# All products with own rows in plain float32 on two column halves of TensorE; 16 more slots for loaded weights

### Which function is being tuned?

```python
h = x
h = h + hybrid_mixer(rmsnorm(h))        # below
h = h + memory_cross_attention(rmsnorm(h), mem)   # 4 heads of 128
h = h + (silu(xn @ w_gate) * (xn @ w_up)) @ w_down   # xn = rmsnorm(h), 2816 hidden
return rmsnorm(h)

# hybrid_mixer: xn @ w_in gives c_q (384), c_kv (256), k_rope (32), q_f, k_f, v_f (512 each), f_logit (8)
# latent family: q = rmsnorm(c_q) @ w_uq, k and v = rmsnorm(c_kv) @ w_ukv, rotated part of 32, 8 heads of 64
# forgetting family: q_f, k_f, v_f, scores plus the difference of cumulated log sigmoid(f_logit)
# both causal softmax attentions; merged = concat(rmsnorm(o_mla), rmsnorm(o_fox)) @ w_out
```

### What does the change do?

1. `direct(n)` now holds for every own product. One function `own_chunk` serves them all: chunk c on column half c % 2, in plain float32, from the loaded slot. Split are only `ckvf`, `vf`, `kf`, `uk`, `uv`, `mk`, `mv`: 56 pieces instead of 154. Their high half is ACT's, their low half DVE's; GpSimd makes none.
2. The gains that were multiplied into the weights of `cq`, `qf` and `uq` go into the own rows: `x_own` is the sum of the two parts times the gain (GpSimd), `cq_t` and `mixed_t` get theirs from DVE as they leave PSUM. `mo_t` and `ff_t` are copied once by ACT.
3. PV makes only the two 64 x 64 blocks that are wanted, one on each column half.
4. The late slots are 32 instead of 16, of the freed split buffers, of `vm`, `vf`'s and `kf`'s regions and others.
5. A split or direct piece is planned at most 14 pieces ahead of the product (direct ones 8 before, split ones by free slots alone).

```diff
 def direct(n):
-    return PIECES[n][0][-1].isdigit()
+    return PIECES[n][0] not in ("ckvf", "vf", "kf", "uk", "uv", "mk", "mv")
...
-AHEAD = 8
+AHEAD = 14
...
-        elif step == ("PV", MLA, PAIRS - 1):
-            free += range(SPLIT, SPLIT + SPLIT_M)
-        elif step == ("take", "vf"):
-            free += range(SPLIT + SPLIT_M, SPLIT + SPLIT_M + SPLIT_X)
-        while n < NP and (last is not None and n < last + AHEAD if direct(n) else allowed and free):
+        while n < NP and n < (-1 if last is None else last) + AHEAD and (direct(n) or allowed and free):
...
-LATE_SLOTS = {"latents": (2, ("vm", 1, 1)), "rows": (2, ("memT", NM - 1, 1)), "tokens": (1, ("vf", NT - 1)),
-              "operands": (3, ("PV", FOX, PAIRS - 1)), "own": (1, ("wof", 1)), "memory": (4, ("mv", NM - 1)),
-              "mem values": (3, ("MPV",))}
+LATE_SLOTS = {"latents": (2, ("vm", 1, 1)), "rows": (2, ("memT", NM - 1, 1)), "latent values": (2, ("PV", MLA, PAIRS - 1)),
+              "tokens": (5, ("vf", NT - 1)), "keys": (2, ("S", FOX, PAIRS - 1)), "operands": (3, ("PV", FOX, PAIRS - 1)),
+              "memory": (4, ("mv", NM - 1)), "halves": (SPLIT, ("mv", NM - 1)), "mem values": (3, ("MPV",))}
...
-            pool.tensor_copy(x_own, xt[:, :, :, 0:OWN].bitcast(F32)).then_inc(own_copied, 1)
+            link(pool.tensor_tensor(x_own[:, :, :], xt[:, :, 0, 0:OWN].bitcast(F32), xt[:, :, 1, 0:OWN].bitcast(F32), ALU.add))
+            pool.wait_ge(gains_loaded, 16)
+            pool.tensor_tensor(x_own[:, :, :], x_own[:, :, :], gains_of("mix", 0, KD), ALU.mult).then_inc(own_copied, 1)
...
                 elif kind == "MPV":
-                    take_hi(step, (mo_t[:, :, 0, :], by_head(step)))
+                    take_whole(step, (mo_t, by_head(step)))
...
-            def own_product(dst, both, rhs, first, last):
-                pe.matmul(dst, both, rhs[0], start=first, stop=False, skip_group_check=True)
-                return pe.matmul(dst, both, rhs[1], start=False, stop=last, skip_group_check=True)
+            def own_chunk(dst, lhs, rhs, c, chunks):
+                of = slice(c % 2 * OWN, (c % 2 + 1) * OWN)
+                return pe.matmul(dst[of, :], lhs, rhs, start=c < 2, stop=c >= chunks - 2, skip_group_check=True)
...
-                        mm = pe.matmul(bank[b][:, 0:P], v[:, t, p * P:(p + 1) * P], probs_t[:, t, :], start=t == 0,
-                                       stop=t == NT - 1, skip_group_check=True)
+                        for j in range(2):
+                            of = slice(j * OWN, (j + 1) * OWN)
+                            mm = pe.matmul(bank[b][of, of], v[:, t, (2 * p + j) * HD:(2 * p + j + 1) * HD],
+                                           probs_t[:, t, of], start=t == 0, stop=t == NT - 1, skip_group_check=True)
```

More of the change, by code:

```diff
@@ L305, in plan_slots @@
     for region, (count, _) in LATE_SLOTS.items():
-        late[LATE_STEPS[region]] = range(first, first + count)
+        late.setdefault(LATE_STEPS[region], []).extend(range(first, first + count))
         first += count
@@ L472, in build @@
         mq_cleared = sem("mq_cleared")
[L473 removed]
+        mq_scaled = sem("mq_scaled")
         own_copied = sem("own_copied")
@@ L487, in build, with split_pieces @@
                 released.append((w_used, count))
[L489 to L495, removed]
+        def split_pieces(n):
+            return sum(not direct(m) for m in range(n + 1))
         def raw(n):
@@ L570, in halves, with gain, gains_of @@
             return hi[:, c0:c1], lo[:, c0:c1]
[L572 to L583, removed]
+        def gain(group, first=0, count=1):
+            return gains[:, GAIN_AT[group] + first:GAIN_AT[group] + first + count]
+        def gains_of(group, first, count):
+            return gain(group, first, count).unsqueeze(2).to_broadcast([P, count, OWN])
         block = ctx.enter_context(nc.Block())
@@ L1288, in run_gemm @@
                             end(mm, keys[u])
-                elif name in TO_ROWS or name == "uq":
-                    src = {"wof": mixed_t[:, FOX], "wom": mixed_t[:, MLA], "mo": mo_t, "down": ff_t, "uq": cq_t}[name]
-                    mm = own_product(bank[use[keys[0]][0]][:, 0:WIDTH[n]], both(src, chunk), halves(n), first, last)
-                    end(mm, keys[0])
-                else:
-                    src = x_own if name in ("cq", "qf") else h_t
-                    per = KD // len(GEMMS[name])
+                else:
+                    src = {"wof": mixed_t[:, FOX], "wom": mixed_t[:, MLA], "mo": mo_t, "down": ff_t, "uq": cq_t, "cq": x_own,
+                           "qf": x_own}.get(name, h_gained)
+                    chunks = {"wof": PAIRS, "wom": PAIRS, "mo": H_MEM, "down": NF, "uq": CQ}.get(name, KD)
+                    per = KD * HALF // sum(GEMMS[name]) if name == f"gate{LAST_GROUP}" or name == f"up{LAST_GROUP}" else 1
                     width = WIDTH[n] // per
-                    for k in range(per if direct(n) else 0):
-                        c = i * per + k
-                        rows_of = slice(c % 2 * OWN, (c % 2 + 1) * OWN)
-                        mm = pe.matmul(bank[use[keys[0]][0]][rows_of, 0:width], h_gained[:, c // 4, c % 4, :],
-                                       raw(n)[:, k * width:(k + 1) * width], start=c < 2, stop=c >= KD - 2,
-                                       skip_group_check=True)
-                    for k in range(0 if direct(n) else per):
-                        mm = own_product(bank[use[keys[0]][0]][:, 0:width], both(src, i * per + k),
-                                         halves(n, k * width, (k + 1) * width), first and k == 0, last and k == per - 1)
+                    for c in range(chunk * per, chunk * per + per):
+                        mm = own_chunk(bank[use[keys[0]][0]][:, 0:width], src[:, c, :], raw(n)[:, (c - chunk * per) * width:
+                                       (c - chunk * per + 1) * width], c, chunks)
                     end(mm, keys[0])
```

140 lines of the change are left out of this document (42 added, 98 removed).

### What does the profiler show before the change?

How to read it: one execution, slowest core, us unless ns; L and a number is a source line. 1 busy time by engine, 2 the same in 40 slices (tenths; PEclk the granted TensorE clock), 3 DMA queues, 4 the chain that set the end, 5 groups by cost and what they waited for, 6 DMA issues and landing times.

```text
span 284.4 us, 4872 instructions; the slowest of 8 cores (279.6 to 284.4 us)
## 1 busy us (share of the span) xinstructions
PE 235.4 (83%) x1201; PEld 173.2 (61%) x1201; DVE 184.3 (65%) x294; ACT 154.5 (54%) x329; POOL 96.7 (34%) x96
## 2 busy tenths in 40 slices
PE   0569999998988899999988699579999957768760
PEld 0559977897666687889977476456433324435330
DVE  0499759985694572679877985541333308999962
ACT  2873487866537546398394884434322327676402
POOL 1394011000140400359631767410000016994661
PEclk9986999999999999999999999899999995988875
DMA  6995845547692222227978994799999999999301
GB/s 158 287 328 145 269 136 161 175 134 273 179 324 90 76 75 74 76 74 250 303 266 244 282 351 134 237 306 332 349 342 332 334 300 323 349 342 353 83 0 37
DMA packets 19355, 63.17 MB, mean 222 GB/s; under 512 B 2560, under 2 KB 2688, under 8 KB 19328
## 3 DMA queue, kind: packets, MB, share of 16 engines
q1 hardware_dynamic: 18960, 61.54, 67.5%
q0 software_dynamic: 368, 1.31, 1.7%
HBM read 62.58 MB, written 0.26 MB: 221 GB/s over the span
## 4 chain that ended last, share of the span: by engine, by line
PE 50%; DVE 17%; issue 12%; DMA 8%; ACT 6%; SPq 2%; POOL 2%; DVEq 0%; ACTq 0%; POOLq 0%
PE bank L1224 9%; PE bank L1226 8%; PE bank L1225 8%; DMA w_raw<-in_w 7%; PE bank L1230 6%; PE bank L1302 6%; PE bank L1231 5%; PE bank L1236 3%; DVE w_lo L578 2%; SPq L525 2%; PE bank L1406 2%; DVE late_split_x L578 2%; DMA rows<-in_x 2%; DVE resid L979 2%; POOL w_lo L578 1%
## 5 line engine op out<-in xcount | busy, mean ns | idle before, releaser
L583 DVE SCALAR_TENSOR_TENSOR w_lo<-w_raw,gains,w_hi 128x256 fp32r<-128x256 f32 (+3 forms) x66 | 39.0, 631 | 9.7 <-ACT w_hi L736 9.4
L736 ACT ACTIVATE w_hi<-w_raw,gains 128x512 fp32r<-128x512 f32 (+3 forms) x70 | 38.6, 605 | 7.9 <-PE bank L1226 7.7
L759 ACT ACTIVATE lower<-bank 64x512 f32<-64x512 f32 (+2 forms) x25 | 14.0, 562 | 35.5 <-PE bank L1231 18.1
L1230 PE MATMUL bank<-w_hi,region_v 128*128 128x512 f32 x34 | 17.8, 524 | 10.0 <-POOL w_lo L578 3.7
L1224 PE MATMUL bank<-w_hi,region_x 128*128 128x296 f32 (+1 forms) x64 | 24.4, 382 | 1.2 <-DVE w_lo L583 0.9
L1226 PE MATMUL bank<-w_hi,region_x 128*128 128x296 f32 (+1 forms) x64 | 23.2, 363 | 0.0
L1225 PE MATMUL bank<-w_lo,region_x 128*128 128x296 f32 (+1 forms) x64 | 23.2, 363 | 0.0
L1236 PE MATMUL bank<-ident,rows 128*128 128x128 f32 (+2 forms) x79 | 12.1, 307 | 12.7 <-DVE rows L985 12.7
L578 POOL TENSOR_TENSOR w_lo<-w_raw,w_hi 128x512 fp32r<-128x512 f32 x10 | 16.2, 1623 | 12.1 <-ACT w_hi L736 9.9
L777 ACT ACTIVATE probs<-bank,neg_max 128x512 f32<-128x512 f32 (+1 forms) x10 | 6.4, 645 | 25.3 <-DVE neg_max L1144 22.2
L1236 PEld LDWEIGHTS bank<-ident,rows 128*128 128x128 f32 (+2 forms) x79 | 10.0, 160 | 15.2 <-issue 14.6
(11 more groups left out here) (292 smaller groups left out, 681.2 us busy)
## 6 DMA issues: line engine op xcount, KB each, us to landing
w_raw<-in_w SPq DMA_DIRECT2D x48, 512.0 KB, 7.1
late_latents<-in_w SPq DMA_DIRECT2D x10, 512.0 KB, 9.5
late_values<-in_w SPq DMA_DIRECT2D x10, 512.0 KB, 16.5
late_memory<-in_w SPq DMA_DIRECT2D x10, 512.0 KB, 18.6
late_operands<-in_w SPq DMA_DIRECT2D x9, 512.0 KB, 10.7
rows<-in_w SPq DMA_DIRECT2D x8, 512.0 KB, 10.7
w_raw<-in_w SPq DMA_DIRECT2D x12, 256.0 KB, 3.6
w_raw<-in_w SPq DMA_DIRECT2D x7, 384.0 KB, 9.8
```

The source lines that it names most:

```text
L583: return engine.scalar_tensor_tensor(lo, raw(n), gains[:, g:g + 1], hi, ALU.mult, ALU.subtract)
L736: act.activation(halves(n)[0], raw(n), ACT.Copy, scale=1.0 if g is None else gains[:, g:g + 1]).then_inc(w_hi_act, 1)
L759: act.activation(lower[:, n % 2, 0:width], bank[b][OWN:P, 0:width], ACT.Copy, scale=scale).then_inc(bank_hi[b], 1)
L1230: pe.matmul(dst, both, rhs[0], start=first, stop=False, skip_group_check=True)
```

### What were the times without the change?

| | us |
|---|---|
| median of 3 runs (lowest, highest) | 285.83 (284.98, 288.51) |
| the profiled execution | 285.96 |
| its span on core 0, the slowest | 284.4 |
| shortest span of the 8 cores | 279.6 |
| PE busy | 235.4 (83%) |
| DVE busy | 184.3 (65%) |
| ACT busy | 154.5 (54%) |
| GpSimd busy | 96.7 (34%) |
| read from HBM | 62.58 MB |

### Faster or slower?

The edit saved 6.8% of the run time.

The changed kernel takes 266.44 us (median; 265.67 to 266.77 without one execution of 290.84 us, in which four cores of one die had a granted clock of 0.81 to 0.89; executions slowed in this way stay out of every comparison below). The ratio to the kernel before is 0.932, 95% interval 0.928 to 0.936. The profiled execution took 266.77 us, with a span of 265.1 us on core 6. The forecast was 265.5 us.

What follows compares the result with a forecast made beforehand. The weight stream, stopped by missing slots, was taken as the bound: mv's end at 180.9 us plus 72.9 of stream, 1.5 landing, 0.9 last products, 7.8 tail and 1.6 around the span gave 265.6, forecast 265.5 us, range 257 to 277.

Steps and rivals of the forecast that it cites:

- First stretch: Loads from 126.5 us to the end of mv: slabs 43 to 74, 16.6 MB, 50 us at 330 GB/s.
- End of mv at 180.9 us: Last mv product on TensorE: moves from 176.95 to 180.9 us, the sum of the TensorE terms being +3.9 us.
- Lone groups of cq: cq 0 to 3, single between ckvf products: 0.66 instead of 0.35 us each at the upper end, +1.2 us.
- Changing between whole and half array: 18 groups of own products between full ones: 0.12 us taken per group, +2.2 us (0 to 3.6).
- PV: Attention's values' product as eight 64 x 64 blocks instead of four 128 x 128: +0.8 us for eight (-3.2 to +6.4).
- Waits gone: TensorE waits up to the end of mv that vanish with the splits: -0.8 us at mq and -1.0 us elsewhere.
- The start of the gates at 192.8 us: Gate products: from 190.73 us, 3.9 us later through mv and 1.8 us earlier through mo's dropped second step.
- Second stretch: Loads from the end of mv on: slabs 75 to 120, 24.1 MB, 72.9 us at 330 GB/s.
- Landing, last products, tail: After the stream's end: 1.5 us to land, 0.9 us for two products, 7.8 us of sum, norm and store.
- The rival of a stream that is never stopped: If mv ends by 177 us, both parts of the stream join: 261.6 us; chance 0.17.
- The other three: Stream not earlier, 275.3 us (0.10); short groups don't pair, 280.2 us (0.06); slower clock, 291.5 us (0.04).
- the clock's rival: Single half-array products among full ones drop the clock to 1.2 GHz ahead of mv's end: 291.5 us; chance 0.04.

Runs made afterwards that it cites:

- The later slots: The changed kernel with the 13 slots freed by the last mv product coming free only with MPV; 271.3 and 271.8 us, ratio 0.946.
- the missing early slots: The changed kernel without eight late slots that come free ahead of the end of mv (latent values 2, tokens 4, keys 2); 279.87 us, ratio 0.9755.
- the eleven raw buffers: The changed kernel with eleven instead of eight buffers for raw weights and six instead of nine freed split buffers; 263.32 us, ratio 0.921.
- the run with whole products: The changed kernel with attention's values' product as whole 128 x 128 products instead of two on quarters of the array; 268.08 us, ratio 0.923.

### Why the prediction came out right, and where its steps didn't

- **What bounds the kernel (the stream; holes come from a lack of slots): right.** The later slots, the missing early slots and the eleven raw buffers each moved the end by about the time of the bytes that they moved.
- **First stretch, slabs up to 74 in by 177 us: right.** Share 0.94 at 308 GB/s, and still 0.97 over the 7 us in which slab 75 issued (176.29 us). Not all of it was in: slab 74 landed at 179.6 us.
- **End of mv at 180.9 us: wrong by 4.7 us; it was 176.2.** The sum gave +3.9 us on TensorE; over the core medians it is +0.2 us. The terms: *Lone groups of cq* were mis-sized, 0.79 us for 384 columns and not the 0.66 of my upper end. *Changing between whole and half array* cost 0.2 us a group, the upper end of 0 to 0.2, not 0.12. The Trainium skill (TensorEngine Tiling (Array Packing), Key Properties) says that changing the tiling mode drains TensorE. By the groups of own products the trace agrees, at 0.2 us for entering and leaving together; by the running sums it again doesn't:

```profile
79.69 0.39 PE L1296 MATMUL bank<-mask_bf,ident_bf 128*128 128x512 bf16 x1
79.73 2.19 PE L1264 MATMUL bank<-region_v 128*64 128x512 f32 x8
81.76 0.39 PE L1144 MATMUL bank<-region_x,w_halves 128*128 128x512 f32 x1
```

Again nine products take 2.07 us. They are 64 columns wide too, but in fp32r, and the own groups are plain float32; which of the two differences makes the price is not shown. These two terms made the first stage +4.7 us on a core at full clock where I had +3.3 (cq 1.2, uq 1.1, eleven changes less what pairs save). *uq* took 3.26 us with its two changes, and 3.08 + 0.24 were forecast. *wof*, at 0.9 us for its parted products, cost next to nothing: the own products of the last two stages grew by 0.2 us in all. *PV* was forecast at +0.8 us and brought -1.0, by the run with whole products. *Waits gone* was the biggest miss: I counted 1.8 us, and 3.9 went behind the first stage (2.7 in the middle, 1.2 in the last). The 1.6 us that most cores lost in the first stage stand against 2.4 us of slower clock there, and core 2, without it, waits as long as before. The one that I had named, mq's 0.8 us, stayed, at 1.1 us; the rest was a guess of 1.0 us, where adding up TensorE's idle time by stage in the trace of before, and asking for each wait whether the releaser sat behind splits, would have given it. In sum +3.9 became +0.2, which is 3.7 us of the miss. Last, I counted from core 0, which took 156.8 us for what the median core does in 155.3, at a granted clock of 0.50 from 20 to 25 us: 1.5 us, less 0.5 us by which core 6 started its products later.
- **The start of the gates at 192.8 us** was 186.7. Of the miss 4.7 us come from mv. mo starts 4.4 us behind mv's last product against 6.2 before (1.8 us, as forecast). The rest lies between mo and the gates, 6.1 instead of 7.6 us: in the kernel before the first mo passes stood 0.43 us apart, those behind 185.8 us 0.23, and I took over the slow ones. 60 records again take 13.19 us, as in the earlier trace rows.
- **Second stretch, 46 slabs in 72.9 us at 330 GB/s: wrong by 4.7 us; they took 77.6 us.** About half of it is bytes: 320 GB/s over the 77.7 us are 24.9 MB, and the 46 slabs are 24.1. The other 0.8 MB, 2.3 us, are what was still under way of the first stretch and the small loads. The other half is rate: the start had a dent (264 GB/s from 177 to 185 us), and 215 to 230 us ran at 314. I took the rate of a stretch in the middle of a stream for one with its start and end.
- **The two misses of 4.7 us cancel.** Either one alone would have put the forecast 4.7 us off. In part they are linked, since an mv that ends early meets a first stretch that is not through; that they are of one size, and the forecast of 265.5 us within 1 us, is luck.
- **Landing, last products, tail.** 1.5 us to land and 0.9 us for the last products were forecast. From 253.9 us it took 3.4 us, for four products instead of two at a granted clock of 0.60; the last load landed at 255.1 us. On the seven other cores the last product ended 1.3 us behind the last landing, on this one 2.2. The tail of 7.8 us is exact.
- **The rival of a stream that is never stopped (0.17)** had its condition met, mv ending by 177 us, and its mechanism is what the trace shows. Its time, 261.6 us, missed by the same rate. With the forecast's own mv step in its place it was the nearer picture. The other three didn't occur: half-array products overlap in pairs, the share stood at 0.94, and the clock was 1.00 from 30 us to the last products. From 25 to 30 us it was 0.93, so the sign that was to speak for the clock's rival (below 1 between 25 and 170 us) is met to the letter, but core 0 of the kernel before had 0.94 there too.
- **What would show it**: the share near 1 to 175 us, no wait of the load queue for a split behind the dip, single cq at twice the pitch of paired (0.79 against 0.36): right. Not right: mv near 181 us; the dip, which was one of 1.5 us of stream; and the waits for loads, which were to come at the last few down products and begin at 239.9 us, with some twenty of the 44 to go.
- **Uncosted altogether** was how the gain divides. By ratio the precision without new slots (and with one slot less, up to 1.6 us) gives 12 us (0.957) and the early slots 7; by time (278.56 against 285.83 and 266.44 us) they give 7 and 12, since the kernel before took 291.2 us on that chip, at lower granted clocks. down's splits alone give 7.6 us, so all other splits that went are worth 0 to 5 us. The freed split buffers of mv give nothing that shows. No run gives the kernel before the new slots and nothing else.

### What carries over to other kernels?

Price a buffer by when it comes free: one slab of room ahead of the point from which the stream is the bound is worth up to the time of one slab (1.6 us here; three raw buffers gave 1.2 us each, the early eight 0.9 to 1.7), and the same room where the stream already runs is worth nothing. A busy TensorE and a stream below its rate in the same stretch is a hole that comes back at the end, even though nobody waits in it. Plain float32 on half the array belongs in twos or more: count groups, not products, since the lone one costs as much as the pair, and each group 0.2 us more.

### What did the runs show that I had not expected?

- A lone 384-column product in plain float32 on one column half takes 0.79 us, two of them side by side 0.80.
- A group of plain float32 products on column halves costs 0.2 us for entering and leaving, half ahead of it and half behind it from start to start; column-half products of fp32r between full ones cost nothing of the kind.
- The granted clock can stand between its two levels for long: 0.81 to 0.83 from 185 to 254 us on six cores of one chip, on the slowest with TensorE busy 68.35 of 69 us; the changed kernel, with the same products there, had 1.00 on another. And 0.60 over 254 to 256 us, after a wait for loads of 1.98 us.
- A stream of 0.5 MB loads runs at 336 to 345 GB/s in its best stretches (140 to 155 and 170 to 177 us) and at 320 over the 78 us of the second stretch.
